# Five more projection chunks of a decoder step as seven block products, on one Trainium2 core

### Which function is being tuned?

```python
proj = xn @ w_in                       # B_a, C_a, X_a, V_b, G_b, Q, gate logits (3 x 1024)
ya = (a_b * ya) @ w_out_a
ub = b_val * jax.nn.sigmoid(b_glu)
yb, new_b = causal_dwconv(buf_b, ub, conv_b_w)                  # 31 taps
yb = jax.nn.silu(layernorm(yb + conv_b_bias, ln_b_g, ln_b_b)) @ w_out_b
g = jax.nn.sigmoid(gate_logits + b_gate).reshape(bsz, t, N_BRANCH, D_MODEL)
merged = g[:, :, 0] * ya + g[:, :, 1] * yb + g[:, :, 2] * yx
h = x + merged @ w_o
h = h + (jax.nn.silu(hn @ w_ff_gate) * (hn @ w_ff_up)) @ w_ff_down
```

### Which lines change?

Of the eight chunks of branch A's stage (gates and output in turns) those at places 2, 4 and 6, counted from 0, all gates, and the first two gate chunks of branch B become seven block products. DVE makes the turned activations a second time (`ta`) during branch X and rounds them during B_a. A third set of weight sums lies where the branch rows lay. Taps are dealt out anew: 55 remain for branch A's stage, as before, but 11 of them now stand in its last quarter, ahead of the sums of the conv tiles. The squares of the layer norm get six places in place of two, and the turn of the convolution's tail (`ctail`) moves ahead of B_a. In the feed-forward part a seven-product chunk is loaded with three transfers in place of two, the first of which waits only for the sums that read its block.

```diff
+SEVENS = (*(C_B + j for j in GLU_SEVEN), *range(C_A + 2, C_A + 8, 2), C_GB, C_GB + 1)
+
+
+def is_value(c):
+
+    return c < C_Q and c % 2 == 1
+
+
+def set_of(c):
+
+    return 2 if c == C_GB + 1 else c % 2
+
+
+def nth(c):
+
+    return SEVENS.index(c)
+
+
+def halves_in(c):
+
+    return 16 * sum(n % 2 == c % 2 for n in SEVENS[:nth(c) + 1])
+
+
+def combs(c):
+
+    return sum(5 if is_value(n) else 4 for n in SEVENS[:nth(c)])
...
     use("so3")
     use("x", 16)
+    use("ctail")
     use("ba", 8)
-    use("ctail")
     use("a", 16)
     use("gb", 10)
...
-    sgB = at("sgB", [P, KT, TOK], f32, o_h)
+    sgB = at("sgB", [P, KT, TOK], f32, o_bh + 4 * ACTV)
...
-    ln_sum = at("ln_sum", [P, TOK], f32, o_p2l)
-    uao = at("uao", [TS + 2, D], f32, o_p2h)
+    ta = [at(f"ta_{n}", [P, 4, PAIRS, HALF], f32r, o) for n, o in (("h", o_p2h), ("l", o_p2l))]
+    ta_f = at("ta_f", [P, 4, PAIRS * HALF], f32, o_p2l)
...
-          for i, o in enumerate((o_h, o_mg))]
-    sw_f = [at(f"sw_f{i}", [P, 4, PAIRS * P], f32, o + 4 * HK * 4 * P) for i, o in enumerate((o_h, o_mg))]
+          for i, o in enumerate((o_h, o_mg, o_bl + 4 * ACTV))]
+    sw_f = [at(f"sw_f{i}", [P, 4, PAIRS * P], f32, o + 4 * HK * 4 * P) for i, o in enumerate((o_h, o_mg, o_bl + 4 * ACTV))]
...
+        def gate_places(j):
+
+            return [sgB[:, 2 * j + n // 2, n % 2 * HALF:(n % 2 + 1) * HALF] for n in range(4)]
+
+        squares_at = [sg[:, 0, 0:TOK], sg[:, 1, 0:TOK], *(sgB[:, n, :] for n in range(4, 8)), sg[:, 0, 0:TOK], sg[:, 1, 0:TOK]]
...
+            def first_block_free(s):
+
+                if is_seven(s):
+                    sp.wait_ge(st_sum, 3 * sevens(s) + 3)
+                else:
+                    raw_free(s)
...
+            def first_block(s):
+
+                n = ORDER[s][1]
+                w, col = (wfg, wfu)[n % 2], n // 2 * CW
+                first_block_free(s - 2)
+                sp.dma_start(raw_f[:, s % 2, 0, :].rearrange("p (r n) -> p r n", n=P), w[:, 0:HK, col + P:col + CW]) \
+                    .then_inc(w_loaded[s % 2], 16)
...
+                    first_block(s)
+                    raw_free(s - 2)
+                    sp.dma_start(raw_f[:, slot, 1, :].rearrange("p (r n) -> p r n", n=P), w[:, HK:KT, col + P:col + CW]) \
+                        .then_inc(w_loaded[slot], 16)
...
+                if 1 <= n <= 4:
+                    act.wait_ge(t_step, 14)
+                    nc.scalar.activation(ta[0][:, n - 1, :, :].rearrange("p r t -> p (r t)"), ta_f[:, n - 1, :], ACT.Copy) \
+                        .then_inc(t_hi, 1)
+
+
+            for it in range(4):
+                c, u0 = C_A + 2 * it, T["a"] + 4 * it
+                if it:
+                    first_copy(c, u0, quarters(0)[0])
+                split(c + 1, 1, u0 - 1)
+                if it == 0:
+                    act.wait_ge(uao_stored, 32)
+                else:
+                    seven_minus(c + 2, u0 + 1)
+                for j in range(2):
+                    if it == 0:
+                        done(u0 + j)
+                        act.wait_ge(acc_read, u0)
+                        logits = halves(u0 + j)
+                    else:
+                        act.wait_ge(acc_read, u0 + 2)
+                        logits = two(sg[:, j, 2:SG])
+                    nc.scalar.activation(two(sg[:, j, 2:SG]), logits, ACT.Sigmoid, bias=param(2 * it + j, R_BG + BR_A)) \
+                        .then_inc(a_sig, 1)
+                if it == 0:
+                    seven_minus(c + 2, u0 + 1)
+                blocks_hi(c + 2)
...
-                if k >= 2:
-                    act.wait_ge(ln_acc, k - 1)
-                nc.scalar.activation(sg[:, k % 2, 0:TOK], ubyb[:, k, 0:TOK], ACT.Square).then_inc(ln_sq, 1)
+                if k >= 6:
+                    act.wait_ge(ln_acc, 1)
+                nc.scalar.activation(squares_at[k], ubyb[:, k, 0:TOK], ACT.Square).then_inc(ln_sq, 1)
...
+            def gates_of(j, use):
+                for n in (2 * j, 2 * j + 1):
+                    act.wait_ge(acc_read, use + 2)
+                    nc.scalar.activation(sgB[:, n, :], sgB[:, n, :], ACT.Sigmoid, bias=param(n, R_BG + BR_B)).then_inc(gb_sig, 1)
...
+            seven_minus(C_GB + 1, gb - 1)
+            sums_hi(C_GB + 1, 0)
+            sums_hi(C_GB + 1, 1)
+            ln_square(0)
+            ln_square(1)
+            first_copy(C_GB, gb + 1, gate_places(0)[0])
+            ln_square(2)
+            ln_square(3)
+            raw_hi(C_GB + 1)
             for k in range(4, 8):
                 ln_square(k)
-            gate_b(1, gb + 2)
-            gate_b(2, gb + 3)
-            gate_b(3, gb + 4)
+            split(C_GB + 2, 0, gb + 2)
+            first_copy(C_GB + 1, gb + 3, gate_places(1)[0])
+            gates_of(0, gb + 1)
+            gates_of(1, gb + 3)
...
+            def quarter_again(n):
+
+                ks, toks = ((0, early), (1, late), (0, late), (1, early))[n]
+                src = [x[:, ks * PAIRS:(ks + 1) * PAIRS, toks] for x in xn]
+                V.tensor_tensor(ta_f[:, n, :].rearrange("p (r t) -> p r t", t=HALF), f(src[0]), f(src[1]), ALU.add) \
+                    .then_inc(t_step, 1)
+
+            def turned_again():
+
+                q1, q2, q3, q4 = (ta_f[:, n, :] for n in range(4))
+                dve.wait_ge(t_step, 10)
+                V.tensor_tensor(q1, q1, q3, ALU.subtract).then_inc(t_step, 1)
+                dve.wait_ge(t_step, 11)
+                V.tensor_tensor(q3, q3, q2, ALU.subtract).then_inc(t_step, 1)
+                dve.wait_ge(t_step, 12)
+                V.tensor_tensor(q2, q2, q1, ALU.add).then_inc(t_step, 1)
+                dve.wait_ge(t_step, 13)
+                V.tensor_tensor(q4, q4, q2, ALU.subtract).then_inc(t_step, 1)
+
             for p in range(4):
                 u0 = T["x"] + 4 * p
-                taps(16 if p else 12)
+                if p == 1:
+                    for n in range(4):
+                        quarter_again(n)
+                elif p == 2:
+                    turned_again()
+                taps((12, 14, 14, 16)[p])
...
+            def sum_tiles():
+
+                dve.wait_ge(so_lo, NH)
+                dve.wait_ge(cs_step, KT)
+                dve.wait_ge(cv_step, KT * K_B)
+                for k in range(1, KT):
                     V.tensor_tensor(ln_sum[:, :], ubyb[:, k, 0:TOK], ubyb[:, 0, 0:TOK] if k == 1 else ln_sum[:, :],
                                     ALU.add).then_inc(ln_step, 1)
-                    dve.wait_ge(ln_step, k)
-
+                    if k < KT - 1:
+                        dve.wait_ge(ln_step, k)
 
             for it in range(4):
-                u0 = T["a"] + 4 * it
+                c, u0 = C_A + 2 * it, T["a"] + 4 * it
+                taps((6, 3, 4, 4)[it])
+                if it:
+                    first_sums(c, u0, quarters(0))
+                    taps((6, 6, KT * CV - made)[it - 1])
+                    last_sums(c, u0, quarters(0))
+                if it == 0:
+                    dve.wait_ge(ba_lo, KT)
+                seven_sums(c + 2, 0, u0 + 1)
+                seven_sums(c + 2, 1)
+                sums_low(c + 2, 0)
+                sums_low(c + 2, 1)
                 if it < 3:
-                    taps(((14, 5), (14, 4), (14, 4))[it][0])
+                    taps(5)
                 else:
-                    sum_first_tiles()
-                    dve.wait_ge(cs_step, KT)
-                    dve.wait_ge(cv_step, KT * K_B)
-                    V.tensor_tensor(ln_sum[:, :], ubyb[:, KT - 1, 0:TOK], ln_sum[:, :], ALU.add).then_inc(ln_step, 1)
+                    sum_tiles()
                 dve.wait_ge(a_sig, 2 * it + 2)
                 for j in range(2):
                         .then_inc(a_step, 1)
                     dve.wait_ge(a_step, n + 1)
                     V.tensor_tensor(merged[:, n, :], merged[:, n, :], sg[:, j, 2:SG], ALU.add) \
-                        .then_inc(acc_read, 1 if j else 3)
-                    if it < 3 and j == 0:
...
+            def less_mean(k):
+                V.tensor_tensor(two(ubyb[:, k, 0:TOK]), two(ubyb[:, k, 0:TOK]), halves(gb), ALU.subtract).then_inc(ln_sub, 1)
+
+            def add_square(k):
+                dve.wait_ge(ln_sq, k + 1)
+                V.tensor_tensor(total, total, squares_at[k], ALU.add).then_inc(ln_acc, 1)
+                dve.wait_ge(ln_acc, k)
+
+            seven_sums(C_GB + 1, 0, T["a"] + 15)
+            seven_sums(C_GB + 1, 1)
             done(gb)
-            for k in range(KT):
-                ins = V.tensor_tensor(two(ubyb[:, k, 0:TOK]), two(ubyb[:, k, 0:TOK]), halves(gb), ALU.subtract)
-                ins.then_inc(ln_sub, 1)
+            for k in range(4):
+                less_mean(k)
+            first_sums(C_GB, gb + 1, gate_places(0))
+            for k in range(4, KT):
+                less_mean(k)
             dve.wait_ge(ln_sq, 1)
-            V.tensor_copy(total, sg[:, 0, 0:TOK]).then_inc(acc_read, 1)
+            dve.wait_ge(ln_sub, KT)
```

(138 more changed lines are left out.)

66 lines of the change are left out of this document (25 added, 41 removed).

### Where does the old version spend its time?

The page is one execution under the profiler, slowest core; times in us unless marked ns, Lnnn a source line. Parts: engine busy times, 40 slices in busy tenths (PEclk is TensorE's granted clock), DMA queues, the critical chain, the costliest instruction groups (busy, mean ns, idle before and its releaser), DMA issues.

```text
span 1062.4 us, 20369 instructions
## 1 busy us (share of the span) xinstructions
PE 1051.5 (99%) x8703; PEld 1044.8 (98%) x8703; DVE 764.7 (72%) x1290; ACT 489.2 (46%) x560; POOL 114.5 (11%) x93
## 2 busy tenths in 40 slices
PE   9999999999999999999999999999999999999997
PEld 8999999999999999999999999999999999999996
DVE  6797888889888775686742855488777557688754
ACT  6745554544334353453446623344455245366432
POOL 4671000002300000000000000000000000000000
PEclk9999999999999999999999999999999999999999
DMA  8958787789787778668876653321687355487512
GB/s 299 293 172 198 170 214 195 221 211 306 234 242 160 198 198 181 176 156 197 199 188 158 172 203 117 98 82 48 158 214 169 118 140 140 126 201 181 158 40 81
DMA packets 155353, 186.19 MB, mean 175 GB/s; under 512 B 4822, under 2 KB 145454, under 8 KB 150262
## 3 DMA queue, kind: packets, MB, share of 16 engines
q1 hardware_dynamic: 121894, 106.64, 32.1%
q0 software_dynamic: 8496, 56.10, 26.6%
q10 hardware_dynamic: 24880, 22.26, 6.8%
HBM read 122.34 MB, written 7.54 MB: 122 GB/s over the span
## 4 chain that ended last, share of the span: by engine, by line
PE 90%; DMA 5%; POOL 1%; ACT 1%; DVE 1%; ACTq 0%; issue 0%; SPq 0%; DVEq 0%; POOLq 0%
PE acc L2436 38%; PE acc L2454 19%; PE acc L2860 11%; PE acc L2812 9%; PE acc L2819 5%; PE acc L2622 3%; DMA w_raw<-in_w_v_dram 2%; POOL w_l L776 1%; PE acc L2630 1%; DMA ws_l<-w_raw 1%; PE acc L2701 1%; PE acc L2408 1%; PE acc L2677 1%; DMA w_raw<-in_w_ff_gate_dram 1%; DMA w_raw<-in_w_ff_up_dram 1%; DMA w_raw<-in_w_k_dram 1%
## 5 line engine op out<-in xcount | busy, mean ns | idle before, releaser
L2436 PE MATMUL acc<-big_h,w_h 128*128 128x260 f32 x1536 | 310.8, 284 | 0.0
L2436 PE MATMUL acc<-big_l,w_h 128*128 128x260 f32 x1536 | 308.5, 282 | 0.0
L2436 PEld LDWEIGHTS acc<-big_h,w_h 128*128 128x128 f32 x1536 | 236.1, 188 | 0.5
L2436 PEld LDWEIGHTS acc<-big_l,w_h 128*128 128x128 f32 x1536 | 236.5, 188 | 0.0
L2454 PE MATMUL acc<-big_h,w_l 128*128 128x260 f32 x1536 | 193.0, 282 | 0.0
L2454 PEld LDWEIGHTS acc<-big_h,w_l 128*128 128x128 f32 x1536 | 188.1, 188 | 0.2 <-DMA w_l<-w_raw 0.2
L1573 DVE SCALAR_TENSOR_TENSOR ubyb<-ubyb,prm 128x512 f32<-128x512 f32 x240 | 180.3, 751 | 7.1
L807 ACT ACTIVATE w_h<-w_raw 128x1024 fp32r<-128x1024 f32 x112 | 112.2, 1052 | 95.3 <-DMA w_raw<-in_w_in_dram 29.5
L2812 PE MATMUL acc<-x_h,ws_h 128*128 128x260 f32 x504 | 125.9, 282 | 0.3 <-ACT cp L1299 0.2
L2812 PE MATMUL acc<-x_l,ws_h 128*128 128x260 f32 x504 | 125.7, 282 | 0.0
L2812 PEld LDWEIGHTS acc<-x_h,ws_h 128*128 128x128 f32 x504 | 94.8, 188 | 0.7 <-ACT cp L1299 0.7
(11 more groups left out here) (335 smaller groups left out, 1537.8 us busy)
## 6 DMA issues: line engine op xcount, KB each, us to landing
w_l<-w_raw POOLq DMA_DIRECT2D x37, 1024.0 KB, 8.1
w_raw<-in_w_in_dram SPq DMA_DIRECT2D x32, 1024.0 KB, 5.6
ws_l<-w_raw POOLq DMA_DIRECT2D x18, 768.0 KB, 6.5
w_raw<-in_w_ff_gate_dram SPq DMA_DIRECT2D x18, 512.0 KB, 5.3
w_raw<-in_w_ff_up_dram SPq DMA_DIRECT2D x18, 512.0 KB, 5.2
k_st<-in_cache_mem_k_dram ACTq DMA_DIRECT2D x8, 1024.0 KB, 9.0
v_st<-in_cache_mem_v_dram ACTq DMA_DIRECT2D x8, 1024.0 KB, 13.6
w_raw<-in_w_v_dram SPq DMA_DIRECT2D x4, 1024.0 KB, 8.5
```

The costliest lines, as they stand in the source:

```text
L2436: last = M.matmul(out[:, b, 0:HALF], w_h[:, slot, k, cols], xs[:, k_at + k, b * HALF:(b + 1) * HALF], start=start and k == 0 and xs is x[0 ...
```

### How long did it take before?

| what | value |
|---|---|
| median of three runs | 1065.49 us |
| profiled execution: its time, its span | 1064.31 us, 1062.4 us |
| TensorE matmul busy | 1051.5 us, 99% |
| DVE busy | 764.7 us, 72% |
| ACT busy | 489.2 us, 46% |
| granted TensorE clock, mean | 0.998 |

### What was expected?

The prediction took TensorE, 99% busy, to bound every stage the change touches. It set 7 to 8 us of new waits against 7.5 us saved and forecast 1065.2 us, range 1060.5 to 1069.5 us.

### What happened to the run time?

The kernel needs nearly the same time, 0.27% more.

The changed kernel takes 1067.57 us (median of 11 runs, 1066.26 to 1069.81) against 1065.04 us before (11 runs, 1063.29 to 1066.26): ratio 1.0027, 95% interval 1.0019 to 1.0035. It is slower by 2.5 us, which is clear of the noise. The profiled execution after took 1066.94 us, its span is 1065.2 us against 1062.4 us. One execution among all those told of here, one of the ten of the kernel with the root ahead of two sigmoids, ran in a slow state and took 2633.84 us; no ratio counts it.

What follows compares the result with a forecast made beforehand.

Steps and rivals of the forecast that it cites:

- The saving: Five converted chunks on TensorE: a plain chunk takes 11.55 us, one of seven products 10.06 us, giving back 7.5 us.
- DVE late at the end of branch A's stage: Branch A's last quarter: DVE ends at about 26 us, TensorE at 21.6, so TensorE idles 4.5 to 5 us.
- The stretch from mean to variance: Branch B's first gate chunk: the copy of the first product stands behind two squares on ACT, about 1 us.
- The root of the variance: Layer norm: root some 2.4 us later behind two more sigmoids, costing 1.5 to 2 us at branch B's output.
- The feed-forward load: Feed-forward part: the earlier first load may give back a few tenths of a microsecond.
- the middle term: Between mean and variance: about 1 us for ACT's copy of the first product in branch B's first gate chunk.

### Why was the prediction wrong?

The forecast was 1065.2 us and no change that counts; measured were 1067.57 us, slower by 0.27% than the 1065.04 us before. That is inside the range given, but an outcome to which the forecast gave a chance of 0.28. The main cause of the outcome: the five chunks do take some 7 us of matmuls off TensorE, and TensorE lost all of it and 2.5 us more in one stretch of 60 us, by waiting for DVE and ACT and by the low clock behind the longest wait. With four moves of existing steps on those two engines, and no work taken out, the same kernel takes 1059.73 us, 0.54% under the kernel before.

- **The saving.** The forecast counted 7.5 us for five plain chunks of 96 matmuls that become 84. About right: 60 matmuls at 11.55 us for 96 are 7.2 us, and a pair of one plain and one converted chunk went from 23.11 us to 21.55 us.
- **DVE late at the end of branch A's stage.** The forecast laid out DVE's quarter step by step (15 taps, sums for a chunk, seven tile sums) and had TensorE idle 4.5 to 5 us ahead of the mean. Measured: 4.14 us. Dealing seven taps (single steps of the convolution) to earlier places, at which DVE stood idle for 5.0 and 5.5 us, cut it to 0.65 us, branch A's stage by 3.5 us and the time to 1064.76 us.
- **The stretch from mean to variance.** This is the step that failed. The forecast was about 1 us, a wait of TensorE for ACT's copy of the first product of branch B's first gate chunk, which stands behind two squares. Lost were 3.1 us: the stretch has 2.89 us less of matmuls and lasted 24.20 us against 23.94 us. The copy that the forecast named kept nobody in the changed kernel, since TensorE came late to it at its lower clock; in the kernel with seven taps dealt earlier it kept TensorE 0.85 us, and 0.31 us where transposes filled the wait for the mean. The one that counted was the second gate chunk's, for which TensorE waited 1.34 us. It stands behind a split of weights of 3.9 us on ACT, which itself comes after two squares that wait for DVE's first sum of squares. The end of the stretch was set by this chain of DVE and ACT. That is shown by a run in which transposes kept TensorE's clock at 1.00 over the wait for the mean: the first products behind it ran twice as fast, the waits for copies grew from 1.34 us to 2.1 us, and the stretch lasted 24.2 us all the same. With the four moves (the seven taps earlier, both copies earlier, two sigmoids later) it lasts 21.9 us. The forecast took each wait as a piece to be added to TensorE's own time and didn't follow the chain on the other two engines to its end.
- **The clock.** The forecast had no term for it. After the 4.14 us of idle time TensorE ran at its lower level, 1.2 GHz, for some 3.2 us, about 1.5 us of lost work. In the changed kernel as it is, the run with transposes shows that this loss alone was worth nothing between mean and variance, since the chain of DVE and ACT ended no earlier without it; but with the taps dealt earlier, a wait of 1.78 us for the second copy was followed by 3.4 us at that level, and there it came on top: that stretch lasted 26.2 us.
- **The root of the variance.** The forecast had it 2.4 us later, behind two more sigmoids on ACT, and 1.5 to 2 us of waits at branch B's output, as the normalised rows had under a microsecond to spare. Right in kind, a little small: the reciprocal behind the root started 9.3 us after the variance's matmul against 6.7 us, 2.6 us later, and 2.3 us were lost. With the two sigmoids behind the root the time is 1065.05 us, and the part from the variance to the mean ahead of the feed-forward part lasts 123.4 us, as before the change.
- **The feed-forward load.** The forecast gave it a few tenths. With the old load put back the time was 1068.34 us at the same ratio to the kernel before, 1.0027; it is worth nothing that can be told.

Summed as the forecast did it: 7.2 us saved; lost were 4.2 us in branch A's stage, 3.1 us between mean and variance, 2.3 us behind it. That is 9.6 us of loss against 7.2 us, where the forecast had 7 to 8 us against 7.5 us. Of the miss of some 2.4 us, 2 us lie in the middle term; the end of branch A's stage came out a little below the forecast, the root and the saving a little on the bad side. (The profiled executions also differ by 0.9 us ahead of branch A's first merge, within what equal kernels differ by, and by half a microsecond the other way in the feed-forward part.)

### What carries over to other kernels?

Where TensorE is at 99% and a change moves work from it to DVE and ACT, lay out each of those engines' own order over the whole stretch, up to the first point where TensorE needs the last result; a term per wait is too small. Waits in one such chain hide each other: between branch A's first merge and the feed-forward part the traces of three kernels with one move each are 1.4, 0.4 and 2.3 us shorter, and that of the kernel with all three and one more 8.1 us. Read this from stretches inside the traces: the medians of whole runs (2.8, 1.6, 2.5 and 7.8 us less) are too coarse for it, since the first 480 us alone differ by up to 2.2 us between executions of equal code. The cure was not less work but the order: bring forward what TensorE waits for (the copy, the root), put off what it doesn't (the sigmoids), and deal out filler work such as taps to where the engine has slack.

### What did the runs show of the hardware?

- Idle time of 4.1 us on TensorE was followed by a granted clock of 0.5 in all four traces that had it, and how long it stayed so differed: until about 557 us in the changed kernel's trace (3.2 us of work), until 558.1 us after an equal wait that ended at 552.29 us (5.8 us of work).
- Shorter gaps can do it too: 0.85 us and, 11 us later, 1.78 us of waiting were followed by matmuls 0.215 us apart instead of 0.12 us, between about 571.3 and 574.6 us, in the kernel with seven taps dealt earlier. Waits of 0.31 us and, later, the same 1.78 us in the kernel with the transposes were not: the granted clock stayed at 1.00.
- 38 float32 transposes of 128 x 128, 0.11 us apart, in place of 4.1 us of idle time kept the clock at 1.00.
